# A two-block kernel with a product-key memory: V split at 1152 columns, six places for rows and five for dense tiles

### Which function is being tuned?

```python
def block(args):
    xb, ib, gb = args
    u = U[ib]
    h = jax.nn.gelu(jnp.einsum('thkd,td->thk', u, xb).astype(jnp.float32), approximate=False)
    w = (gb * h).astype(xb.dtype)
    return jnp.einsum('thk,thkd->td', w, V[ib])
```

### What was edited?

The cut of V moves from column 1280 to 1152, so that the dense pieces are 512, 512 and 128 columns and the rows 896. Rows get six places and dense tiles five; the places no longer lie in one stretch: two row places and the fifth dense place lie in memory that the U stage's rows had. The sixth gather waits for the end of the memory products (`kv_taken`), and GpSimd's one-hots come after five gathers in place of four. The first four dense tiles are still multiplied early for m = 0, and VectorE's early share of the last step moves from the head HN - 3 to HN - 1.

```diff
-CD = 1280
+CD = 1152
...
-        HN, US, GS, VS, OS, LO = MT * PH, 6, 4, 4, 4, 16
+        HN, US, GS, VS, OS, LO = MT * PH, 6, 6, 5, 4, 16
...
-        Vg = spot(22272, GS, CG)
-        Vd = spot(22272 + GS * CG, VS, CD)
+        GS0, GS1 = 3, 5
+        vgs = [spot(MEM + CG * (s - GS0) if GS0 <= s < GS1 else 22272 + CG * (s if s < GS0 else s - GS1 + GS0), CG)
+               for s in range(GS)]
+        VS0 = 4
+        vds = [spot(22272 + (GS - 2) * CG + s * CD if s < VS0 else MEM + (GS1 - GS0) * CG, CD) for s in range(VS)]
...
-                            if at == GS:
+                            if at == GS1:
...
+                            if at == GS1:
+                                pool.wait_ge(kv_taken, 2 * NKV)
                             if at >= GS:
                                 pool.wait_ge(vg_used, at - GS + 1)
...
-                        if i >= VS:
+                        if i >= P // 32:
                             dense(i, 0)
                         dense(i, 1).then_inc(vd_used, 1)
...
-                            if n == HN - 3 and j == 0:
+                            if n == HN - 1 and j == 0:
```

More of the change, by code:

```diff
@@ L1087, in build @@
         assert 31488 + 2 * CU <= 33280 and 34560 + 2 * OS * NKEY <= MEM
-        Vg = spot(22272, GS, CG)
-        Vd = spot(22272 + GS * CG, VS, CD)
-        assert 22272 + GS * CG + VS * CD <= 30464
+        GS0, GS1 = 3, 5
[3 more added lines that the diff above has]
+        vds = [spot(22272 + (GS - 2) * CG + s * CD if s < VS0 else MEM + (GS1 - GS0) * CG, CD) for s in range(VS)]
+        assert 22272 + GS0 * CG <= 20736 + UG0 * GU and (GS1 - GS0) * CG <= 2 * GU
+        assert 22272 + (GS - 2) * CG + VS0 * CD <= 30464 and (GS1 - GS0) * CG + CD <= SUMS
         kx, vx = spot(31488, XH * XD // P, TX), spot(33536, MT, XH * XD)
@@ L1304, in _ @@
                             sp.wait_ge(vd_used, i - VS + 1)
-                        sp.dma_start(Vd[:, i % VS, :], a["peer_vd"][i * P:(i + 1) * P, :]).then_inc(vd_in[i % VS], 16)
+                        sp.dma_start(vds[i % VS], a["peer_vd"][i * P:(i + 1) * P, :]).then_inc(vd_in[i % VS], 16)
                         if i == 80:
@@ L1357, in _ @@
                             nc.gpsimd.indirect_dma_start(
-                                Vg[:, at % GS, :], None, a["peer_vg"],
+                                vgs[at % GS], None, a["peer_vg"],
                                 bass.IndirectOffsetOnAxis(ap=idx[:, n, j:j + 1], axis=0)).then_inc(vg_in[at % GS], 16)
@@ L1547, in dense @@
                             to = PS[:, 2 * m + at // BANK, :] if w == BANK else PS[:, 4 + m, 0:w]
-                            last = nc.tensor.matmul(to, weights_of[m][:, i // LO, :, i % LO], Vd[:, i % VS, at:at + w],
+                            last = nc.tensor.matmul(to, weights_of[m][:, i // LO, :, i % LO], vds[i % VS][:, at:at + w],
                                                     start=(i == 0), stop=(i == NKEY - 1))
@@ L2081, in _ @@
                                 dve.wait_ge(vg_used, at)
-                            nc.vector.scalar_tensor_tensor(hc, Vg[:, at % GS, :], dots[:, m, h * PTOP + j:h * PTOP + j + 1], hc,
+                            nc.vector.scalar_tensor_tensor(hc, vgs[at % GS], dots[:, m, h * PTOP + j:h * PTOP + j + 1], hc,
                                                            ALU.mult, ALU.add).then_inc(vg_used, 1)
```

### Where does the old version spend its time?

The page is one execution under the profiler, slowest core; times in us unless marked ns, Lnnn a source line. Parts: engine busy times, 40 slices in busy tenths (PEclk is TensorE's granted clock), DMA queues, the critical chain, the costliest instruction groups (busy, mean ns, idle before and its releaser), DMA issues. The chain is left out here.

```text
span 3628.9 us, 51080 instructions
## 1 busy us (share of the span) xinstructions
PE 3559.8 (98%) x20690; PEld 3153.1 (87%) x20690; DVE 2110.4 (58%) x4178; ACT 636.3 (18%) x1425; POOL 950.6 (26%) x797
## 2 busy tenths in 40 slices
PE   8999999999999999999999999999999999999999
PEld 7878887899998888888888777777899999999988
DVE  5883102055545499855898444445366767666653
ACT  0002202100002112222366000000221122222100
POOL 0000100101000156566786455454100121222000
PEclk9999999999999999999999999999999999999999
DMA  5434432344444799999994999998434322221352
GB/s 219 147 132 139 141 129 96 116 158 173 185 187 186 272 335 399 405 409 382 350 338 162 350 334 334 349 334 319 149 140 152 128 89 99 100 99 70 151 194 109
DMA packets 159591, 776.66 MB, mean 214 GB/s; under 512 B 19540, under 2 KB 21484, under 8 KB 123644
## 3 DMA queue, kind: packets, MB, share of 16 engines
q1 hardware_dynamic: 101112, 518.52, 38.9%
q0 software_dynamic: 57344, 251.69, 18.6%
q10 hardware_dynamic: 900, 3.17, 0.3%
HBM read 762.67 MB, written 10.64 MB: 213 GB/s over the span
## 5 line engine op out<-in xcount | busy, mean ns | idle before, releaser
L424 PE MATMUL PS<-mem,ring 128*128 128x272 f32 (+1 forms) x2816 | 646.7, 392 | 1.2 <-DVE mem L938 1.2
L424 PEld LDWEIGHTS PS<-mem,ring 128*128 128x128 f32 x2816 | 541.1, 193 | 104.6 <-issue 6.0
L1330 POOL DMA_INDIRECT mem<-in_peer_ug,idx x256 | 352.1, 1375 | 536.4 <-DVE idx L1944 335.0
L2082 DVE SCALAR_TENSOR_TENSOR mem<-mem 128x768 f32<-128x768 f32 x256 | 261.0, 1020 | 288.3 <-DMA mem<-in_peer_vg,idx 281.7
L1997 DVE CUSTOM_DVE_ANT_0 mem<-mem 128x1152 f32<-128x1152 f32 x256 | 348.1, 1361 | 81.5 <-DMA mem<-in_peer_ug,idx 80.3
L1469 PE MATMUL PS<-mem 128*128 128x256 f32 x1792 | 387.7, 379 | 0.7 <-DMA mem<-in_peer_ud 0.7
L1469 PEld LDWEIGHTS PS<-mem 128*128 128x128 f32 x1792 | 340.2, 190 | 48.0 <-DMA mem<-in_peer_ud 1.9
L1357 POOL DMA_INDIRECT mem<-in_peer_vg,idx x256 | 278.1, 1086 | 285.3 <-DVE mem L2082 225.9
L432 PEld LDWEIGHTS PS<-mem,ring 128*128 128x128 f32 x3136 | 350.3, 192 | 0.1
L432 PE MATMUL PS<-mem,ring 128*128 128x128 f32 x3136 | 350.3, 275 | 0.0
L2428 PE MATMUL PS<-mem,ring 128*128 128x128 f32 x2560 | 313.3, 276 | 0.9 <-issue 0.6
(11 more groups left out here) (439 smaller groups left out, 4489.5 us busy)
## 6 DMA issues: line engine op xcount, KB each, us to landing
ring<-in_first_tiles SPq DMA_DIRECT2D x143, 1024.0 KB, 4.8
ring<-in_dn_tiles SPq DMA_DIRECT2D x88, 1024.0 KB, 5.0
mem<-in_peer_vd SPq DMA_DIRECT2D x128, 640.0 KB
mem<-in_peer_ud SPq DMA_DIRECT2D x128, 448.0 KB
ring<-in_out_panels SPq DMA_DIRECT2D x16, 2048.0 KB, 9.1
ring<-in_w_out SPq DMA_DIRECT2D x8, 2048.0 KB, 11.9
ring<-in_peer_wq SPq DMA_DIRECT2D x8, 2048.0 KB, 9.8
mem<-second_keys SPq DMA_DIRECT2D x64, 256.0 KB
```

Source lines behind the costliest of these rows:

```text
L424: last = nc.tensor.matmul(PS[:, 4 + n % 4, 0:T if wide else TX], wslots[slot_of[n]][:, k, :], x, start=(k == 0), stop=(k == KT - 1))
L1330: nc.gpsimd.indirect_dma_start(ugs[at % US], None, a["peer_ug"], bass.IndirectOffsetOnAxis(ap=idx[:, n, j:j + 1], axis=0)).then_inc(u_in[a ...
L2082: nc.vector.scalar_tensor_tensor(hc, Vg[:, at % GS, :], dots[:, m, h * PTOP + j:h * PTOP + j + 1], hc, ALU.mult, ALU.add).then_inc(vg_used, 1)
```

### What were the times without the change?

| What | us, or as named |
|---|---|
| median of 3 runs (lowest to highest) | 3625.81 (3624.34 to 3627.47) |
| the profiled execution's own time | 3630.57 |
| its span | 3628.9 |
| TensorE busy, VectorE busy, GpSimd busy | 3559.8 (98%), 2110.4 (58%), 950.6 (26%) |
| dense multiplications of V (L1548), first to last start | 1949.3 to 2529.5 |
| TensorE idle before them, for a dense tile of V | 0.8 |
| row adds (L2082), first to last start | 1981.7 to 2534.6 |
| mean of one row add | 1.02 |
| VectorE idle before row adds, for the gather | 281.7 in all |
| transfers, slices of 90.7 us in the U stage (1270 to 1900 us) | 335 to 409 GB/s |
| transfers, slices in the V stage (1996 to 2540 us) | 319 to 350 GB/s |

### Did it help?

Change in run time: -0.27%.

The changed kernel takes 3615.74 us (median of 10 runs, 3613.03 to 3621.74) beside 3626.01 us of the kernel before on the same chip (10 runs, 3622.28 to 3630.03). The ratio is 0.9973, with a 95% interval of 0.9965 to 0.9981: about 10 us or 0.27% faster. The profiled execution has a span of 3613.2 us (before 3628.9).

A forecast was written before the change was run, and what follows sets the result against it. It took TensorE, busy throughout the dense stage and held by strided weight loads, as the bound. From 3625.8 us, plus 4 for the stage, less 6.6 at its end, it forecast about 3623 us, range 3604 to 3634.

The forecast's parts named there:

- The class that it called likeliest: Whole kernel: a time within 0.2% of the kernel before, chance 0.54; faster by over 0.2% had 0.28, slower 0.18.
- The narrower piece gives TensorE almost nothing, since the next weight load has to pass behind it.: Dense stage: third piece falls from 216 to 122 ns by columns, 48 us, but the strided load steps no faster than 222 to 229 ns.
- The stage keeps its length or grows by 3 to 7 us.: TensorE's dense stage: unchanged, or longer by 512 times 6 to 13 ns, 3 to 7 us.
- the +4 of the sum: Dense stage: the growth entered in the forecast's sum, 4 us, from the expected 3 to 7 us.
- The rows finish ahead of the dense part, because six places carry more.: Row adds of V: 896 columns but six places for four; the U stage with six moved up to 409 GB/s.
- the rival by which transfers stay at 340 GB/s: Row transfers: 193 MB take 567 us in place of 553, so about 3640 us; no chance of its own given.
- The end gives back 6.6 us.: Stage's end: second transposition, 12.5 us after the dense tiles, needs only 5.9 us from the last adds; 6.6 us back.
- The rival by which the load does not hold the step.: Dense stage: the strided load doesn't hold the step, up to 55 us go, about 3575 us; no chance of its own given.

### Why the forecast held, and which of its steps were off

The forecast was 3623 us with a range of 3604 to 3634, for a kernel that measured 3615.74 beside 3626.01: a little faster, as forecast, but by 10 us where the sum said 3. The class that it called likeliest, a change within 0.2%, was missed by a little: the kernel is 0.27% faster.

**The main cause.** The gain comes from the end of the stage, and the end from the number of places. With four places of each kind the row adds ended 5.8 us behind the dense tiles, and TensorE waited 4.88 us before the first transpositions; with six and five the rows were done first, and this wait is gone. With six row and five dense places and the old cut the kernel took 0.9977 of the time before (0.9967 to 0.9987), the whole change 0.9973; with the new cut and the four old places it was slower, 1.0019 (1.0009 to 1.0029). From the last dense multiplication to the end of the transpositions the profiles show 16.4 us before, 8.9 after, 10.9 with the new places and the old cut and 21.6 with the new cut and the old places. The row places are the ones that held the gathers: GpSimd waited 225.9 us for VectorE to free one with four, 20.9 us with six (77.5 with six and the old cut). The fifth dense place can be seen only in TensorE's wait for dense tiles, 0.8 us before and none after; no run has it without the row places.

**"The narrower piece gives TensorE almost nothing, since the next weight load has to pass behind it."** Right, and shown. The load reads its weights 16 elements apart and is recorded at 298 to 301 ns. With loads of 128 neighbouring elements (the products are then those of other experts) it is recorded at 191 ns, the trio of 512, 512 and 128 columns takes 0.973 us in place of 1.075, and the kernel takes 3564.28 us in place of 3615.74. With a third piece of 256 columns the same edit moved the dense part only from 543.7 to 541.5 us. So the load in steps hides almost wholly behind 256 columns and not behind 128. An estimate by subtraction: with 216 ns for a 256-column piece and 1.0745 us for the trio that has contiguous loads, a 512-column piece takes 0.429 us; that leaves 0.217 us for the 128-column piece behind a load in steps, and 0.115 us behind a contiguous one.

The Trainium skill's page "SBUF — State Buffer", section "Door 1: The DMA port swizzle", says that SBUF is read in lines of 16 bytes and that every access which crosses to a new line pays a penalty. The traces agree in kind: at a step of 64 bytes the record grew from 191 to 301 ns. Its page "TensorE: Matmul & The Clock Gate", section "Back-to-back issue gap", says that the spacing of multiplications is set by the load and the multiplication together; by the estimate above the longer of the two did so here, 217 ns of load against 115.

**"The stage keeps its length or grows by 3 to 7 us."** This is the term that was mis-sized. I took the load's pace as its record less 69 to 76 ns, 222 to 229 ns, from loads of other lines; by the estimate above it is 217 ns, 301 less 84. And I set it against 216 ns for the 256-column piece, while behind a load in steps that piece takes 0.220 us (a trio of 1.079 us with the new places and the old cut). The stage did not grow. Its dense part, where each tile is multiplied for both token groups, fell from 545.2 to 542.0 us, of which 0.8 us is a wait for a dense tile that has gone. Against the +4 of the sum that is 7 us, and nearly all of the miss.

**"The rows finish ahead of the dense part, because six places carry more."** Right. A row came every 1.76 us where it had come every 2.17, at 407 GB/s where it had been 341, and VectorE then waited 90 us for TensorE. The bytes grew by 4.5%, and the rival by which transfers stay at 340 GB/s (3640 us) did not come. Its price was also too low: the 553 us that it starts from are 184.5 MB at 334 GB/s, and at that rate 193 MB take 578 us, 25 us more and not 14.

**"The end gives back 6.6 us."** Right in its mechanism; 7.5 us measured. VectorE began the last adds of the dense part 6.7 us behind the last dense multiplication before and at once after, which is the forecast's term. From these adds to the second transpositions it took 5.0 us and not 5.9; 0.4 us of that is the narrower cut, since with the old cut and the new places it took 5.4. Some of the gain went again in a step that the sum does not have: the projection that follows the transpositions (32 multiplications of 256 columns) took 8.77 us in place of 7.08, at a mean granted clock of 0.57 in 2536 to 2540 us where it was 1.00 before. Before, the lower clock had fallen on the first transpositions, which took 5.27 us and not 3.74; there it cost nothing, for the second ones waited another 2.41 us for VectorE.

2.4 us in the dense multiplications, 0.8 of a wait and 7.5 at the end, less 1.7, are 9.0 us of the 10.3 between the medians. The two profiled spans differ by 15.7 us; the stage accounts for 12.3, 1.6 of them from a start that was earlier by that much (it lies between 1980.5 and 1990.2 us in the six profiles), and the projection takes 1.7 back. The other 5.1 us lie in the second block, where GpSimd's products of 512 columns (first to last start) take 505.8 us in the profile before and 500.6 or 500.7 in all others. The profiled execution before took 3630.57 us, above its median of 3626.01, so this part is not counted to the change. Single executions of one kernel lie up to 13 us apart (3626.78 to 3639.45 with the new cut and the old places).

**The rival by which the load does not hold the step.** It gave up to 55 us back, about 3575 us (3625.8 less 55 is 3571). It did not come, as the load does hold the step; the kernel with contiguous loads, at 3564.28 us, shows what it would have been worth.

**What was wrong in the expectations.** For the new cut with the old four places I expected some 30 us more, from rows of 2.3 us. A row of 896 columns came every 2.19 us through four places, one of 768 every 2.17, so the cost was 7 us. For the new places with the old cut I expected an end shorter by 7.5 us; it was 5.5 us shorter, since the second transpositions ran at a granted clock of 0.70.

### What carries over to other kernels?

Before a multiplication is made narrower, find what its weight load costs in the same place: where the load's pace is longer than the columns, the cut gives nothing, and it is the layout of the weights that pays (here 51 us of 3616, so far shown only with the products of other experts: whether the scatter can write the right ones in that layout for nothing was not tried). When two streams end together, each is worth no more than the other allows; more places for the one that ends last shorten the tail, and here the new places, six for rows and five for dense tiles, brought all the gain that could be told from noise. The price of a slower stream must be read as the distance between the two ends, and not from its bytes.

### What did the runs show of the hardware that had not been expected?

A load that takes its 128 float32 weights 64 bytes apart was recorded at 298 to 301 ns, one that takes neighbours at 190 to 191 ns. With a 128-column piece behind it this was worth 51 us in 504 trios, with a 256-column piece 2 us.

A round through four gather places hardly grew with a sixth more bytes: 2.17 us a row with 768 columns at 341 GB/s, 2.19 with 896 columns at 355. With six places the same rows took 1.65 us (398 GB/s) and 1.76 us (407 GB/s).

TensorE's granted clock fell at the stage's end, and where it fell differed between profiles whose waits were nearly the same. The projection behind the transpositions, in the profile before and in the one after:

```profile
2548.56 7.08 PE L2492 MATMUL PS<-mem 128*56 128x256 f32 x32 [2.32 <-PEq L119]
```

```profile
2536.25 8.77 PE L2498 MATMUL PS<-mem 128*56 128x256 f32 x32 [2.33 <-PEq L119]
```

In the one after TensorE had waited 1.47 us before the second transpositions and 2.33 us before the projection. In the profile of the changed kernel with contiguous loads it waited 1.47 and 2.34 us there, and the projection took 7.08 us at the full clock. With the new places and the old cut (waits of 1.84 and 2.34 us) the clock fell twice: the second transpositions took 5.47 us where they take 3.84 at the full clock, and the projection 8.77. So up to 1.7 us in a group of some 30 multiplications can be the clock and not the change. The stretches of the changed kernel behind the stage, with the granted clock as the third number from the end:

```profile
2530.00:2536.00 6.00, 3.84 (x32) 3.65 (x32) 3.60 (x10) 3.35 (x8) 0.00 (x0) 1.00 0.39 161
2536.00:2540.00 4.00, 3.75 (x10) 2.03 (x11) 2.53 (x2) 1.91 (x1) 3.33 (x7) 0.57 0.16 66
2540.00:2545.00 5.00, 5.00 (x25) 2.81 (x23) 0.00 (x0) 0.00 (x0) 4.28 (x12) 1.00 0.87 367
```

Ten multiplications passed in the 4 us at a mean clock of 0.57, so in part at 1.2 GHz, and 25 in the 5 us behind it at 2.4 GHz.
